# Selecting the sample rows' best 256 of 1032 keys: from 64 partitions by whole rows to 128 partitions by half rows

## The diff under test

The scores of a row are laid on two partitions: keys 0 to 511 on one of the first 64, keys 512 to 1031 on one of the other 64 (520 wide, eight of them padded in the first half). Each half goes through the same 32 rounds, its maxima kept as an ordered list of 256. GpSimd copies the scores once, clears two strips, and after every round writes each half's eight maxima, in reversed order of rounds, beside the other half's. 23 further steps on DVE follow the 64: a comparison of the two lists says how many keys each half gives; the smallest taken value is the bound; ties at the bound are counted by ten running sums of 520 wide; and three more operations and a last one make the mask. The steps are dealt out over the same 32 units, 87 in place of 64. The buffers lie in `kidx_pages`, which is free by then. The mask is stored in two DMAs. In `score_keys` a memset of the padding is added, and the copy of 1024 keys out of PSUM becomes two of 512.

```diff
@@ prompt_attention @@
-        if retired or any(mixed(p) for p in range(PAIRS)):
+        if sample_top is not None or retired or any(mixed(p) for p in range(PAIRS)):
             @block.gpsimd
             def _(pool):
+                if sample_top is not None:
+                    sample_top.gpsimd(pool)
...
-                    for i in range(SampleTop.HALVES * u // n, SampleTop.HALVES * (u + 1) // n):
-                        sample_top.half(dve, s, i)
+                    for i in range(SampleTop.STEPS * u // n, SampleTop.STEPS * (u + 1) // n):
+                        sample_top.step(dve, s, i)
@@ SampleTop @@
-    HALVES = 2 * (K_SAMPLE // 8)
+    ROUNDS = K_SAMPLE // 8
+    HALVES = 2 * ROUNDS
+    STEPS = HALVES + 23
+    WIDTH = KEYS - BANK
+    LOWER, UPPER = slice(0, SAMP), slice(SAMP, 2 * SAMP)
...
-        self.scores = mem.enter_context(nc.sbuf_tensor("sample_scores", [SAMP, KEYS], F32))
+        self.scores = mem.enter_context(nc.sbuf_tensor("sample_scores", [P, self.WIDTH], F32))
...
+    def gpsimd(self, pool):
+        pool.tensor_copy(self.all[:, :], self.scores[:, :]).then_inc(self.kept, 1)
+        for x in self.ranks:
+            pool.memset(x[:, 0:BANK], 0.0).then_inc(self.kept, 1)
+        pool.wait_ge(self.kept, 3)
+        for r in range(self.ROUNDS):
+            back = self.ROUNDS - 1 - r
+            pool.wait_ge(self.best_ok, r + 1)
+            pool.tensor_copy(self.other[self.LOWER, back, :], self.best[self.UPPER, r, :]).then_inc(self.mirrored, 1)
+            pool.wait_ge(self.mirrored, 2 * r + 1)
+            pool.tensor_copy(self.other[self.UPPER, back, :], self.best[self.LOWER, r, :]).then_inc(self.mirrored, 1)
+            pool.wait_ge(self.mirrored, 2 * r + 2)
...
+    def step(self, dve, s, i):
+        r, n = i // 2, i - self.HALVES
...
+        if n < 0 and i % 2 == 0:
+            if r:
+                dve.wait_ge(self.replaced, r)
+            dve.max(self.best[:, r, :], self.scores[:, :]).then_inc(self.best_ok, 1)
+        elif n < 0:
+            if r == 0:
+                dve.wait_ge(self.kept, 3)
+            dve.wait_ge(self.best_ok, r + 1)
+            dve.match_replace(self.scores[:, :], self.best[:, r, :], self.scores[:, :], TAKEN).then_inc(self.replaced, 1)
+        elif n < 4:
+            if n == 0:
+                dve.wait_ge(self.best_ok, self.ROUNDS)
+                dve.wait_ge(self.mirrored, 2 * self.ROUNDS)
+            for k in (2 * n, 2 * n + 1):
+                for half, op in ((self.LOWER, ALU.is_ge), (self.UPPER, ALU.is_gt)):
+                    s.ok(dve.tensor_tensor(self.taken[half, :, k], self.best[half, :, k], self.other[half, :, 7 - k], op))
...
+        elif n == 8:
+            s.wait()
+            s.ok(dve.tensor_scalar(self.other[:, :, :], self.best[:, :, :], last, None, ALU.is_gt))
+            s.ok(dve.tensor_scalar(self.ranks[0][:, BANK:], self.all[:, :], last, None, ALU.is_equal))
+        elif n < 19:
+            s.wait()
...
+            src, dst = self.ranks[(n - 9) % 2], self.ranks[(n - 8) % 2]
+            back = 1 << n - 9
+            s.ok(dve.tensor_tensor(dst[:, BANK:], src[:, BANK:], src[:, BANK - back:BANK - back + self.WIDTH], ALU.add))
+        elif n == 19:
+            s.wait()
+            s.ok(dve.tensor_scalar(self.ranks[1][:, BANK:], self.ranks[0][:, BANK:], left, None, ALU.is_gt))
+        elif n == 20:
+            s.wait()
+            s.ok(dve.scalar_tensor_tensor(out=self.ranks[0][:, BANK:], in0=self.all[:, :], scalar=last,
+                                          in1=self.ranks[1][:, BANK:], op0=ALU.is_le, op1=ALU.mult))
+        elif n == 21:
+            s.wait()
+            s.ok(dve.scalar_tensor_tensor(out=self.ranks[1][:, BANK:], in0=self.all[:, :], scalar=last,
+                                          in1=self.ranks[0][:, BANK:], op0=ALU.is_lt, op1=ALU.max))
         else:
-            s.ok(dve.match_replace(self.scores[:, :], self.best[:, :], self.scores[:, :], TAKEN))
-        if i == self.HALVES - 1:
             s.wait()
-            to_mask(dve, self.mask[:, :], self.scores[:, :]).then_inc(self.masked, 1)
+            dve.tensor_scalar(self.mask[:, :], self.ranks[1][:, BANK:], NEG, None, ALU.mult).then_inc(self.masked, 1)
@@ score_keys, vector program @@
+            s.ok(dve.memset(sample_top.scores[SampleTop.LOWER, BANK:], SampleTop.PAD))
...
-                now = slice(32 * g, 32 * g + 32)
-                s.ok(dve.tensor_copy(sample_top.scores[now, 0:PAST_LEN].rearrange("p (g k) -> p g k", g=2), K.ps[0:32, 1:3, :]))
-                s.ok(dve.tensor_tensor(sample_top.scores[now, PAST_LEN:KEYS], NEWO, K.c("new_mask")[0:32, :], ALU.add))
+                low, high = (slice(half + 32 * g, half + 32 * g + 32) for half in (0, SAMP))
+                s.ok(dve.tensor_copy(sample_top.scores[low, 0:BANK], K.ps[0:32, 1, :]))
+                s.ok(dve.tensor_copy(sample_top.scores[high, 0:BANK], K.ps[0:32, 2, :]))
+                s.ok(dve.tensor_tensor(sample_top.scores[high, BANK:], NEWO, K.c("new_mask")[0:32, :], ALU.add))
```

More of the change, by code:

```diff
@@ L2178 @@
 class SampleTop:
-    HALVES = 2 * (K_SAMPLE // 8)
+    ROUNDS = K_SAMPLE // 8
[3 more added lines that the diff above has]
+    LOWER, UPPER = slice(0, SAMP), slice(SAMP, 2 * SAMP)
+    PAD = -2e38
     def __init__(self, nc, K, mem):
         self.K = K
-        self.scores = mem.enter_context(nc.sbuf_tensor("sample_scores", [SAMP, KEYS], F32))
-        self.best = mem.enter_context(nc.sbuf_tensor("sample_best", [SAMP, 8], F32))
+        self.scores = mem.enter_context(nc.sbuf_tensor("sample_scores", [P, self.WIDTH], F32))
@@ L2188, in __init__ @@
         self.mask = K.sample_mask
[L2189 to L2196, removed]
-        else:
-            s.ok(dve.match_replace(self.scores[:, :], self.best[:, :], self.scores[:, :], TAKEN))
-        if i == self.HALVES - 1:
+        self.best_ok, self.replaced, self.mirrored, self.kept, self.masked, self.stored = (
+            K.sem("sample_" + n) for n in ("best_ok", "replaced", "mirrored", "kept", "masked", "mask_stored"))
@@ new lines, in place, with take @@
+    def place(self, free):
+        at = 0
+        def take(*shape):
+            nonlocal at
+            lo, at = at, at + math.prod(shape)
+            return free[:, lo:at].rearrange("p (a b) -> p a b", b=shape[1]) if len(shape) == 2 else free[:, lo:at]
+        self.all = take(self.WIDTH)
+        self.best, self.other, self.taken = (take(self.ROUNDS, 8) for _ in range(3))
+        self.count = take(4)
+        self.ranks = [take(BANK + self.WIDTH) for _ in range(2)]
+    def gpsimd(self, pool):
[10 more added lines that the diff above has]
+            pool.wait_ge(self.mirrored, 2 * r + 2)
@@ new lines, in step @@
+    def step(self, dve, s, i):
+        r, n = i // 2, i - self.HALVES
+        lists = lambda x: x.rearrange("p r k -> p (r k)")
+        share, last, above, left = (self.count[:, c:c + 1] for c in range(4))
+        if n < 0 and i % 2 == 0:
[14 more added lines that the diff above has]
+                    s.ok(dve.tensor_tensor(self.taken[half, :, k], self.best[half, :, k], self.other[half, :, 7 - k], op))
+        elif n == 4:
+            s.wait()
+            s.ok(dve.tensor_reduce(share, lists(self.taken), AX, ALU.add))
+        elif n == 5:
+            s.wait()
+            s.ok(dve.tensor_scalar(self.taken[:, :, :], self.taken[:, :, :], -3e38, 3e38, ALU.mult, ALU.add))
+        elif n == 6:
+            s.wait()
+            s.ok(dve.tensor_tensor(self.taken[:, :, :], self.taken[:, :, :], self.best[:, :, :], ALU.add))
+        elif n == 7:
+            s.wait()
+            s.ok(dve.tensor_reduce(last, lists(self.taken), AX, ALU.min))
+        elif n == 8:
[3 more added lines that the diff above has]
+        elif n < 19:
+            s.wait()
+            if n == 9:
+                s.ok(dve.tensor_reduce(above, lists(self.other), AX, ALU.add))
+            if n == 10:
+                s.ok(dve.tensor_tensor(left, share, above, ALU.subtract))
+            src, dst = self.ranks[(n - 9) % 2], self.ranks[(n - 8) % 2]
+            back = 1 << n - 9
+            s.ok(dve.tensor_tensor(dst[:, BANK:], src[:, BANK:], src[:, BANK - back:BANK - back + self.WIDTH], ALU.add))
+        elif n == 19:
+            s.wait()
+            s.ok(dve.tensor_scalar(self.ranks[1][:, BANK:], self.ranks[0][:, BANK:], left, None, ALU.is_gt))
+        elif n == 20:
+            s.wait()
+            s.ok(dve.scalar_tensor_tensor(out=self.ranks[0][:, BANK:], in0=self.all[:, :], scalar=last,
+                                          in1=self.ranks[1][:, BANK:], op0=ALU.is_le, op1=ALU.mult))
+        elif n == 21:
+            s.wait()
+            s.ok(dve.scalar_tensor_tensor(out=self.ranks[1][:, BANK:], in0=self.all[:, :], scalar=last,
+                                          in1=self.ranks[0][:, BANK:], op0=ALU.is_lt, op1=ALU.max))
+        else:
@@ L2200, in half @@
             s.wait()
```

(13 more changed lines are left out.)

## What the kernel has to compute

```python
def dsa_select(qi, wi, q_pos, ki, k_pos, k_sel):
    s = jnp.einsum('bqhd,bkd->bqhk', qi, ki).astype(jnp.float32) * (IDX_DIM ** -0.5)
    score = jnp.einsum('bqhk,bqh->bqk', jax.nn.relu(s), wi.astype(jnp.float32)) * (IDX_HEADS ** -0.5)
    score = jnp.where(k_pos[None, None, :] <= q_pos[None, :, None], score, -jnp.inf)
    _, idx = lax.top_k(score, k_sel)
    valid = idx <= q_pos[None, :, None]
    return idx, valid

def layer1_sample(h, pos, cache_k, cache_v, cache_kidx, page_table, w_in1, qn_dsa1, kn_dsa1):
    ...
    k_sel = min(TOPK_MAX, (past + T) // 4)
    ...
        idx, valid = dsa_select(qi_b[None], wi_b[None], pos, ki_all[None], k_pos, k_sel)
    ...
        return dsa_attend(q_b[None], k_s[None], v_s[None], valid)[0]
```

## The kernel as it stood

| | before |
|---|---|
| median of 3 runs | 1954.68 us |
| the profiled execution | 1954.86 us, span 1952.8 us |
| PE busy in the span | 1737.7 us (89%) |
| DVE busy in the span | 893.2 us (46%) |
| the sample rows' `max` (L2196) | 32 from 1227.1 us on, the last at 1333.3 us |
| their mask (L2175) | at 1335.9 us, 0.689 us |
| first load of the selected attention (L1687) | at 1347.0 us |

### Profiler output for the unedited kernel

One profiled execution on the slowest core, in us unless ns is written; L12 is line 12 of the kernel. 1 busy time (PEld: TensorE's weight loads), 2 busy tenths in 40 slices (PEclk: granted clock), 3 DMA queues, 4 the chain that ended last, 5 costly groups with the idle time before them and its releaser, 6 DMA issues. The chain is left out here.

```text
span 1952.8 us, 30408 instructions
## 1 busy us (share of the span) xinstructions
PE 1737.7 (89%) x11710; PEld 1425.8 (73%) x11718; DVE 893.2 (46%) x1661; ACT 564.5 (29%) x1087; POOL 102.9 (5%) x91
## 2 busy tenths in 40 slices
PE   5999698889898999999997795787788999999999
PEld 4787466555488997899886474454567999889987
DVE  4448445544443332223226889995445233222323
ACT  3322265232223321122213222453333222112220
POOL 1313013000000000000000022000000000000000
PEclk9999798999898999999998797797898999999999
DMA  5232301999522321333221130002642331233211
GB/s 178 71 108 81 130 17 60 342 367 367 218 68 65 86 76 65 94 102 101 76 65 45 46 89 22 23 1 54 200 135 66 85 86 61 80 87 86 87 60 65
DMA packets 176163, 200.83 MB, mean 103 GB/s; under 512 B 21434, under 2 KB 130682, under 8 KB 176058
## 3 DMA queue, kind: packets, MB, share of 16 engines
q1 hardware_dynamic: 171386, 193.12, 30.9%
q10 hardware_dynamic: 4592, 6.05, 0.9%
q0 software_dynamic: 80, 0.26, 0.0%
HBM read 190.57 MB, written 8.82 MB: 102 GB/s over the span
## 5 line engine op out<-in xcount | busy, mean ns | idle before, releaser
L206 PE MATMUL ps<-feat_lo,w_hi 128*128 128x288 f32 x1408 | 416.8, 296 | 8.6 <-DVEq L2149 8.6
L208 PE MATMUL ps<-feat_hi,w_hi 128*128 128x288 f32 x1408 | 416.7, 296 | 0.0
L207 PE MATMUL ps<-feat_hi,w_lo 128*128 128x288 f32 x1408 | 416.4, 296 | 0.0
L188 DVE TENSOR_TENSOR w_lo<-w_raw,w_hi 128x2048 fp32r<-128x2048 f32 x96 | 220.1, 2293 | 363.7 <-ACT w_hi L182 363.5
L182 ACT ACTIVATE w_hi<-w_raw 128x2048 fp32r<-128x2048 f32 x96 | 183.6, 1913 | 386.3 <-PE ps L214 357.6
L206 PEld LDWEIGHTS ps<-feat_lo,w_hi 128*128 128x128 f32 x1408 | 265.9, 189 | 9.8 <-DVEq L2149 9.8
L207 PEld LDWEIGHTS ps<-feat_hi,w_lo 128*128 128x128 f32 x1408 | 265.9, 189 | 0.0
L208 PEld LDWEIGHTS ps<-feat_hi,w_hi 128*128 128x128 f32 x1408 | 265.8, 189 | 0.0
L206 PE MATMUL ps<-w_lo,feat_hi 128*128 128x512 f32 (+1 forms) x448 | 181.0, 404 | 18.9 <-DVE p_xn L736 6.6
L207 PE MATMUL ps<-w_hi,feat_lo 128*128 128x512 f32 (+1 forms) x448 | 177.1, 395 | 0.0
L208 PE MATMUL ps<-w_hi,feat_hi 128*128 128x512 f32 (+1 forms) x448 | 176.7, 394 | 0.0
(11 more groups left out here) (311 smaller groups left out, 2379.0 us busy)
## 6 DMA issues: line engine op xcount, KB each, us to landing
s_vslot<-in_cache_l_v_dram SPq DMA_DIRECT2D x64, 512.0 KB, 7.5
s_kslot<-in_cache_l_k_dram SPq DMA_DIRECT2D x56, 512.0 KB, 7.2
w_raw<-in_w_gate_dram SPq DMA_DIRECT2D x44, 512.0 KB, 4.0
w_raw<-in_w_up_dram SPq DMA_DIRECT2D x44, 512.0 KB, 5.3
w_raw<-in_w_in_dram SPq DMA_DIRECT2D x18, 1024.0 KB, 5.2
w_raw<-in_w_down_dram SPq DMA_DIRECT2D x16, 1024.0 KB, 5.1
s_vslot<-in_cache_l_v_dram SPq DMA_DIRECT2D x64, 128.0 KB, 2.4
s_kslot<-in_cache_l_k_dram SPq DMA_DIRECT2D x56, 128.0 KB, 2.1
```

What stands on the lines that cost most here:

```text
L188: dve.tensor_tensor(self.K.w_lo[:, n % 2, :], self.K.w_raw[:, n % 2, :], self.K.w_hi[:, n % 2, :].bitcast(F32), ALU.subtract).then_inc(sel ...
L206: pe.matmul(out, lhs[0], rhs[1], start=start, stop=False)
L207: pe.matmul(out, lhs[1], rhs[0], start=False, stop=False)
L208: return pe.matmul(out, lhs[0], rhs[0], start=False, stop=stop)
```

## Forecast, written ahead of the run

DVE was taken as the limit of the sample-row stage, until PE becomes it. DVE's net of about 20 us less should shorten the stage about 17 us, with 0.3 us added in scoring: 1937 us, 8 in 10 between 1930 and 1946.

## On the chip

The kernel needs nearly the same time, 0.42% less.

| | before | after |
|---|---|---|
| median of 12 runs each | 1956.89 us (1949.63 to 1964.04) | 1948.94 us (1945.11 to 1952.61) |
| the profiled execution | 1954.86 us, span 1952.8 us | 1950.22 us, span 1948.4 us |
| DVE busy in the span | 893.2 us | 877.0 us |
| PE's first scores of the stage (L1043) | 1225.59 us | 1226.28 us |
| the sample rows' mask written, starting at | 1335.9 us | 1329.3 us |

The ratio of the times is 0.9958, with a 95% interval of 0.9946 to 0.9971: about 8 us faster, where some 18 us were forecast. (Of the kernel before, 12 runs have their median at 1956.89 us, 2 us above that of the three known ahead.)

A forecast was written before the change was run, and what follows sets the result against it.

The forecast's parts named there:

- DVE is the limit of the stage: Stage where the sample rows are cut: DVE busy 19.69 of 20 us, PE 17.23, ACT 11.93; relief shortens it until PE limits.
- The rounds shrink from 2.51 to 1.45 us and save 34 us: Sample-row rounds on DVE: 0.68 us per instruction at 520 elements, 1.45 us a round for 2.51, about 34 us over 32.
- The closing steps take back about 14 us: Added DVE steps: 520-wide operations about 10 us, sixteen narrow comparisons and some reductions about 4, less the old mask's 0.7.
- PE waits for DVE's reciprocals for 18.6 us, nearly all that PE can give, and the stage loses about 17: Sample-row stage: PE waits 18.6 us for DVE's reciprocals, 4.5 in its tail; the stage should lose about 17 us.
- GpSimd's small copies hide behind the rounds: Sample-row stage: GpSimd's copies cost no time; if they disturb DVE, 1 us per round, the time ends near 1967 us.
- The scoring stage costs 0.3 us more, and the later stages only shift: Scoring stage: the extra copy and the memset add about 0.3 us; the stages that follow shift without a change.

## Review

### Why the time fell by less than half of what was forecast

The forecast was 1937 us, some 18 us less (its terms, 17 us less and 0.3 more than the 1954.7 known then, add up to 1938), and the time fell by about 8 us (1956.89 to 1948.94 us in the medians; ratio 0.9958, 0.9946 to 0.9971).

**The main cause.** At the end of each pair of heads DVE must multiply the pair's result before PE may weigh the next pair, and in DVE's program that product stands behind a reduction and the sample steps of one unit (the `max` and `match_replace` of the rounds, and the 23 closing steps behind them). The change made each step shorter (0.7 us for 1.2) but put three of them there where two had been, at six of the seven ends, so that the steps ahead of the product took 2.2 us instead of 2.5 at the end that was followed. PE's waits at these places fell from 18.6 to 13.2 us only, and PE ran at half its clock for some 3 us behind six of the seven. So the six pairs between the first and the seventh product took 80.9 us after the change and 83.8 before. With the sample steps put behind the product and nothing else altered, the changed kernel took 1932.36 us (ratio to the kernel before 0.9873, 0.9856 to 0.9891), PE's waits fell to 5.9 us, no fall of the clock was left behind them, and the six pairs took 69.0 us. The same reordering in the kernel before gave 1948.58 us (0.9959), with 81.8 us for the pairs. Between these two kernels, which differ by the change alone, lie 16.2 us: that is what the change is worth where DVE's relief can arrive.

Point by point:

- *DVE is the limit of the stage.* Right for the kernel before: with the product ahead of the sample steps its pairs still took 13.6 us, with DVE busy for 19.8 of 20 us. But PE was close behind: between 1260 and 1280 us it stood idle for 2.8 us, 2.06 of them in one wait at a pair's end. In the kernel after neither engine is full: in 20 us DVE is busy for 17 and PE for 16 to 18, and PE waits for DVE at the pairs' ends.
- *The rounds shrink from 2.51 to 1.45 us and save 34 us.* Right: 0.699 + 0.684 + 0.088 = 1.47 us, and 80.4 - 47.1 = 33 us less. Durations scaled from a reduction's fixed part and slope held for these operations too, and 128 partitions cost little more than 64 if anything (a product of 512 wide took 682 ns on 64 partitions and 692 on 128 in the same execution).
- *The closing steps take back about 14 us.* Nearly: 15.7 us; the sixteen narrow comparisons took 212 ns each and not 150. Net, DVE was relieved of 18 us, against 20 forecast.
- *PE waits for DVE's reciprocals for 18.6 us, nearly all that PE can give, and the stage loses about 17.* This is the step that failed: PE's waits fell by 5.4 us, to 13.2, and the stage by 8.5. The size of the wait was right, but it was taken for DVE being late in general. It consisted of seven single waits, one per pair, and each was a wait for an instruction behind a fixed set of others. Such a wait shrinks with what stands ahead of that instruction, not with the total of the engine's work. Listing DVE's instructions ahead of the product, in one pair, would have shown two steps of 1.2 us before, and the new dealing (87 steps over 32 units) puts three into most units of that kind. Without 22 of the closing steps, which is 15 us less of DVE's work, the time fell by another 8 us only (ratio 0.9917): two middle pairs with the same steps at their ends kept 13.70 and 13.74 us, and 6.3 us came from the pairs at whose ends the steps had stood. PE's waits in that run were 1.7 to 1.8 us behind three steps, 1.0 behind two and 0.5 behind none. The forecast also had no term for PE's clock, which is the other part of what PE lost at these ends.
- *GpSimd's small copies hide behind the rounds.* Right for them: 64 copies of 0.19 us, and DVE never waited for one. What was missed is GpSimd's larger copy and two clears at the start of the stage, which stretched two casts on DVE from 0.21 us to 1.61 and 1.07 and delayed PE's first scores by 1.3 us. With these put off until DVE had made the prompt's masks, the casts took 0.21 us again. The Trainium skill, in "SBUF — State Buffer", section "SBUF: two separate sides", says that GpSimd and certain kinds of DVE operations lock one pair of ports against each other, and that "the other fully blocks". The trace agrees: both casts end at 1225.4 us, right behind the last of GpSimd's clears at 1225.3. Whether these casts are of that kind no run shows.
- *The scoring stage costs 0.3 us more, and the later stages only shift.* The first is right: two copies of 0.674 and 0.683 us for one of 1.208, in each of two groups, and a memset of 0.065. The stages from the selected attention on took 602 to 609 us in the six profiles, without an order that follows the edits; in the pair before and after they took 3.4 us more after, and the stage began 0.7 us later, which is why the spans differ by 4.4 us and the stage by 8.5.

**Where the clock comes in.** With waits of 1.7 to 2.0 us PE's granted clock fell to 1.2 GHz for 3 to 4 us behind the first five of the seven pair ends in the changed kernel, and the pairs behind them took 13.7 to 13.9 us. Behind the sixth, after a wait of 2.05 us, it stayed at 2.4 GHz, and that pair took 11.9 us. So the length of a wait alone doesn't tell whether the fall comes. What it costs is read from a pair with the same instructions in two traces: behind the first end the changed kernel's clock fell, and the 99 matmuls up to the next product kept PE busy for 11.80 us; without the closing steps, which come later, the clock stayed at 1.00 there, and the same matmuls took 10.23 us. At the waits of 0.5 to 1.1 us that the reordering left, the clock stayed at 1.00 as well. The Trainium skill, in "TensorE: Matmul & The Clock Gate", section "What's actually happening", says that "the default state is throttled, and activity releases the throttle". The trace agrees in kind: the clock stood at 0.50 when PE's first scores of the stage came, at 1226.3 us, and was at 1.00 between 1233 and 1250 us, with PE at work.

**What stays open.** How the 17 us that the reordering gave to the changed kernel divide was not tried by a run of its own. Shorter waits are 7.3 us of it (13.2 to 5.9). Six falls of the clock went away, and at the 1.6 us measured for one they make some 9 us, as an estimate; with PE at half its clock for 27 us of the stage in the one kernel and for 7 in the other, that is possible. Together this is a little more than the 14.4 us by which the stage got shorter (112.9 to 98.5); DVE, busy again for 19.5 of 20 us, may hold back the rest. What makes the clock fall behind one wait and not behind another stays open too.

### What to carry to other kernels

A wait that the profile adds up to a large total is worth what its single waits consist of. Before counting on a relieved engine, list for one such wait the instructions that stand between the release of its instruction and its start, and count them in the new program. Background work that is dealt out over units of a pipeline did best here behind what another engine waits for, and the unit at which a hand-over happens may deserve less of it, or none ahead of the hand-over. A shorter step and a better place can each bring 8 us alone and 25 us together: here 1957 us became 1949 by either, and 1932 by both.

### What the runs showed of the hardware that was not expected

- GpSimd's copy of 128x520 and two clears of 128x512 (together 1.54 us) held up two DVE casts of 8x128 and 128x128 elements until they were done: 1607 and 1073 ns instead of 210 each. The 64 copies of 64x8 that ran beside DVE's `max` and `match_replace` lengthened neither visibly (704 ns at most for the one, 686 for the other).
- PE's clock fell behind waits as short as 1.71 us and stayed up behind one of 2.05 us, in the same stage of the same execution. In the kernel before it fell behind a wait of 2.02 us and stayed up behind the next, of 2.03. One fall made the same 99 matmuls take 11.80 us in place of 10.23.
